# Softmax sums on GpSimd with one fp32 matmul per query chunk, ALiBi as exp bias only, and a quartered modulation

## The diff under test

Of the attention: the matmul of `P` with ones after each `PV` goes; GpSimd adds each `P` tile into `dacc` (fp32), and one fp32 matmul with ones per query chunk (`D`, now a step on the ring) gives the sums. `PV` writes two banks in turn. `D` is placed two tiles after the chunk's last. The extra matmul that put ALiBi into the scores of slopes 1/2 and 1/4 goes; exp now takes the whole of ALiBi as a bias per key, in pieces of `SPAN[h]` queries (128, 128, 256, then 512), and each head's scale is the plain one. A `P` buffer is free for the next exp only when GpSimd is done with it too.

Of the start: `w_ada` comes in four column quarters, in 1 MB pieces; the first four blocks of `x` are scaled and transposed between the pieces, their transposes are put back over `x` (`xT0`), and scale and shift are applied from there.

```diff
-        if k == LAST_K[j]:
-            yield 1.0, None
-            yield 0.0, ("D", j)
-            yield 1.5, None
-            yield 0.0, ("Y", j)
-            if j < 3:
-                yield 3.0, None
+        for jj in range(4):
+            if k == min(LAST_K[jj] + 2, 39):
+                if jj == 3:
+                    yield 3.0, None
+                yield 0.9, ("D", jj)
+                yield 1.5, None
+                yield 0.0, ("Y", jj)
...
-        if _s[0] in ("S", "L", "N", "GT", "BM", "MT", "GM"):
+        if _s[0] in ("S", "L", "N", "GT", "BM", "MT", "GM", "D"):
...
+        dacc = sb("dacc", [128, 512], F32)[:, :]
...
-        acc, o_ps, den_ps = PS[3], PS[6], PS[7]
+        acc, o_ps = PS[3], PS[6:8]
...
-        adaw = [hT_t[:, 8192 * i:8192 * (i + 1)].bitcast(F32) for i in range(4)]
+        adaw = [hT_t[:, 4096 * i:4096 * (i + 1)].bitcast(F32).rearrange("p (k n) -> p k n", k=2) for i in range(8)]
+        xT0 = RI[:, 0:16384].bitcast(F32).rearrange("p (t n) -> p t n", t=4)
...
         # sync engine: order of the loads at the start
-            for kh in range(16):
-                if kh >= 4:
-                    e.wait_ge(*v_ada.at(kh - 4, 1))
-                e.dma_start(out=adaw[kh % 4], in_=wada_d[kh * 128:(kh + 1) * 128, 0:4096]).then_inc(*d_ada[kh % 4].up(kh))
-                if kh == 3:
+            for n in range(32):
+                q, r = divmod(n, 8)
+                if n >= 8:
+                    e.wait_ge(*v_ada.at(n - 8, 1))
+                e.dma_start(out=adaw[n % 8], in_=wada_v[:, 2 * r:2 * r + 2, 1024 * q:1024 * (q + 1)]).then_inc(*d_ada[n % 8].up(n))
+                if n == 4:
                     for dst, src in ((identf, identf_d), (cbf[:, :], cbf_d), (pow2[:, :], pow2_d), (biasc, biasc_d), (bsh, bsh_d),
                                      (bsc, bsc_d), (g2, g2_d), (gains, gains_d)):
                         e.dma_start(out=dst, in_=src).then_inc(*d_const.up("all"))
-                if kh in (9, 11, 13, 15):
-                    load_x((kh - 9) // 2)
+                if n in (12, 14, 16, 18):
+                    load_x((n - 12) // 2)
...
         # GpSimd
+                    elif s[0] == "S":
+                        k = s[1]
+                        j, i, c0 = TILES[k]
+                        u = p - 1
+                        if p >= 9:
+                            e.wait_ge(*v_pm.at(u, k))
+                        else:
+                            e.wait_ge(*a_ring.at(RING[p, "S", k]))
+                        if i:
+                            e.wait_ge(*p_den.at(u, k - 1))
+                            e.tensor_tensor(out=dacc[:, c0:512], in0=dacc[:, c0:512], in1=Pt[k % 4][:, c0:512], op=ALU.add).then_inc(*p_den.up(u, k))
+                        else:
+                            if j:
+                                e.wait_ge(*t_ring.at(RING[p, "D", j - 1]))
+                            elif u:
+                                e.wait_ge(*t_ring.at(RING[p - 1, "D", 3]))
+                            e.tensor_copy(out=dacc, in_=Pt[k % 4]).then_inc(*p_den.up(u, k))
...
         # ScalarE, start
+            for dh in range(0, 16, 2):
+                e.wait_ge(*t_x.at(0, dh))
+                e.activation(out=xT0[:, :, dh * 128:(dh + 1) * 128], in_=PS[dh % 4].rearrange("p (t n) -> p t n", t=4),
+                             func=AF.Identity).then_inc(*a_x.up("T", dh))
-                    e.wait_ge(*t_x.at(G, dh))
-                    e.activation(out=hT[:, dh, G * 512:(G + 1) * 512], in_=PS[dh % 4], func=AF.Identity,
+                    e.wait_ge(*(t_x.at(G, dh) if G else a_x.at("T", dh)))
+                    src = PS[dh % 4] if G else xT0[:, :, dh * 128:(dh + 1) * 128]
+                    dst = hT[:, dh, G * 512:(G + 1) * 512]
+                    e.activation(out=dst if G else dst.rearrange("p (t n) -> p t n", t=4), in_=src, func=AF.Identity,
                                  bias=Shv[:, dh:dh + 1], scale=Avec[:, dh:dh + 1]).then_inc(*a_x.up(G, dh))
...
         # ScalarE, exp of the scores and reciprocal of the sums
                         if k >= 4:
                             e.wait_ge(*t_pv.at(a, k - 4))
+                            e.wait_ge(*p_den.at(a, k - 4))
                         elif a:
                             e.wait_ge(*t_pv.at(a - 1, k + 36))
+                            e.wait_ge(*p_den.at(a - 1, k + 36))
                         else:
                             e.wait_ge(*d_qs[k].at(28 + k))
-                        bcol = h * 21 + (i - 4 * j + 17)
-                        if h == 2 and c0 < 256:
-                            e.activation(out=Pt[k % 4][:, c0:256], in_=PS[n % 3][:, c0:256], func=AF.Exp, bias=biasc[:, bcol:bcol + 1], scale=1.0)
-                        cc = max(c0, 256) if h == 2 else c0
-                        if h == 2:
-                            bcol -= 2
-                        e.activation(out=Pt[k % 4][:, cc:512], in_=PS[n % 3][:, cc:512], func=AF.Exp, bias=biasc[:, bcol:bcol + 1],
-                                     scale=2.0 ** (-(h + 1)) if h < 2 else 1.0).then_inc(*a_ring.up(n))
+                        for r0 in range(0, 512, SPAN[h]):
+                            lo, hi = max(c0, r0), r0 + SPAN[h]
+                            if lo < hi:
+                                bcol = h * 22 + (i - 4 * j - r0 // 128 + 18)
+                                ins = e.activation(out=Pt[k % 4][:, lo:hi], in_=PS[n % 3][:, lo:hi], func=AF.Exp, bias=biasc[:, bcol:bcol + 1], scale=1.0)
+                        ins.then_inc(*a_ring.up(n))
                     elif s[0] == "D":
                         j = s[1]
-                        e.wait_ge(*t_pv.at(a, LAST_K[j]))
+                        n = RING[p, "D", j]
+                        e.wait_ge(*t_ring.at(n))
                         if j:
                             e.wait_ge(*v_y.at(a, j - 1))
                         elif a:
                             e.wait_ge(*v_y.at(a - 1, 3))
-                        e.activation(out=sd2, in_=den_ps, func=AF.Ln).then_inc(*a_den.up("ln", a, j))
-                        e.wait_ge(*a_den.at("ln", a, j))
+                        e.activation(out=sd2, in_=PS[n % 3], func=AF.Ln).then_inc(*a_ring.up(n))
...
         # VectorE, start
+            def accumulate(n):
+                q, r = divmod(n, 8)
+                part = adas[:, 1024 * q:1024 * (q + 1)]
+                e.wait_ge(*d_ada[n % 8].at(n))
+                for i in range(2):
+                    kh = 2 * r + i
                     if kh:
-                        e.wait_ge(*v_ada.at(kh - 1, hf))
-                        e.scalar_tensor_tensor(out=part, in0=w, scalar=sc[:, kh:kh + 1], in1=part, op0=ALU.mult, op1=ALU.add).then_inc(*v_ada.up(kh, hf))
+                        e.wait_ge(*(v_ada.at(n, 0) if i else v_ada.at(n - 1, 1)))
+                        e.scalar_tensor_tensor(out=part, in0=adaw[n % 8][:, i, :], scalar=sc[:, kh:kh + 1], in1=part, op0=ALU.mult,
+                                               op1=ALU.add).then_inc(*v_ada.up(n, i))
                     else:
-                        e.tensor_scalar(out=part, in0=w, scalar1=sc[:, 0:1], scalar2=None, op0=ALU.mult).then_inc(*v_ada.up(kh, hf))
+                        e.tensor_scalar(out=part, in0=adaw[n % 8][:, 0, :], scalar1=sc[:, 0:1], scalar2=None, op0=ALU.mult).then_inc(*v_ada.up(n, i))
+
+            def scale_x(tb):
+                e.wait_ge(*a_x.at("std", tb))
+                e.reciprocal(out=rstd[:, tb:tb + 1], in_=std[:, tb:tb + 1]).then_inc(*v_x.up("rstd", tb))
+                e.wait_ge(*v_x.at("rstd", tb))
+                e.tensor_scalar(out=xs[tb % 8], in0=xs[tb % 8], scalar1=rstd[:, tb:tb + 1], scalar2=None, op0=ALU.mult).then_inc(*v_x.up("xn", tb))
+
+            for n in range(32):
+                accumulate(n)
+                if n in (20, 21, 22, 23):
+                    scale_x(n - 20)
+                if n >= 24:
+                    dh = 2 * (n - 24) + 1
+                    e.wait_ge(*t_x.at(0, dh))
+                    e.tensor_copy(out=xT0[:, :, dh * 128:(dh + 1) * 128], in_=PS[dh % 4].rearrange("p (t n) -> p t n", t=4)).then_inc(*v_x.up("T", dh))
...
         # VectorE, attention
-                        e.tensor_tensor(out=dst, in0=o_ps, in1=sd2, op=ALU.mult).then_inc(*v_y.up(a, j))
+                        e.wait_ge(*t_pv.at(a, LAST_K[j]))
+                        e.tensor_tensor(out=dst, in0=o_ps[j % 2], in1=sd2, op=ALU.mult).then_inc(*v_y.up(a, j))
...
         # TensorE, start
+            def column_sums(q):
+                e.wait_ge(*v_ada.at(8 * q + 7, 1))
+                for j in range(8 * q, 8 * q + 8):
+                    ins = e.matmul(out=PS[6 + j // 16][:, j % 16:j % 16 + 1], lhsT=adas[:, j * 128:(j + 1) * 128], rhs=onesf[:, 0:1], start=True, stop=True)
+                ins.then_inc(*t_mod.up("T", q))
...
                 transposes(G)
+                if G == 0:
+                    column_sums(3)
...
         # TensorE, attention
```

(98 more changed lines are left out.)

9 lines of the change are left out of this document (6 added, 3 removed).

## What the kernel has to compute

```python
mod = silu(c) @ w_ada + b_ada                  # shift, scale, gate: 3 x 2048 columns
h = rms_norm(x, g_norm) * (1 + scale) + shift
proj = h @ w_in                                # q, k, v, z of 16 heads, and indexer q, k, w
# 8 heads A: each query attends to its top 256 keys by the indexer's score
# 8 heads B: own block of 256 keys (causal) and the 3 best past blocks
s = q @ k.T * 128 ** -0.5 - slope[h] * (t_query - t_key)   # slope 2^-(h+1)
p = softmax(masked(s))
y = (p @ v) * silu(z)
out = x + gate * (y @ w_out)
```

## Baseline

| What | Value |
|---|---|
| time, median of 3 (lowest to highest) | 2429.83 us (2401.06 to 2522.45) |
| profiled execution, its own time | 2406.94 us |
| its span, slowest core (all 8: 2386.4 to 2405.4) | 2405.4 us |
| TensorE matmul busy (PE) | 2105.9 us, 88% |
| ScalarE busy (ACT) | 1246.0 us, 52% |
| VectorE busy (DVE) | 1122.9 us, 47% |
| GpSimd busy (POOL) | 260.5 us, 11% |
| chain that ended last, TensorE's share | 76% |
| 440 to 550 us: PE, DVE, ACT, POOL busy | 105.73, 58.15, 73.83, 4.33 us of 110 |
| 1540 to 1650 us: PE, DVE, ACT, POOL busy | 107.27, 58.95, 59.81, 9.24 us of 110 |
| 2060 to 2130 us: PE, DVE, ACT, POOL busy | 54.96, 34.39, 36.69, 5.61 us of 70 |
| TensorE idle ahead of the PV matmul (L1077) | 68.3 us, of it 34.6 on the mask multiply |

### Profiler output for the unedited kernel

The page is one execution under the profiler, slowest core; times in us unless marked ns, Lnnn a source line. Parts: engine busy times, 40 slices in busy tenths (PEclk is TensorE's granted clock), DMA queues, the critical chain, the costliest instruction groups (busy, mean ns, idle before and its releaser), DMA issues.

```text
span 2405.4 us, 42551 instructions; the slowest of 8 cores (2386.4 to 2405.4 us)
## 1 busy us (share of the span) xinstructions
PE 2105.9 (88%) x13628; PEld 1125.1 (47%) x13628; DVE 1122.9 (47%) x1977; ACT 1246.0 (52%) x2314; POOL 260.5 (11%) x215
## 2 busy tenths in 40 slices
PE   0078979999999889999999898999999999959999
PEld 0065445555454445555454545555545555524444
DVE  5644031553436466564646383554654444471111
ACT  0145136666657666777767664555665655540000
POOL 0011110101010010101010010010010110042330
PEclk9999989999999999999999999999999999979999
DMA  9963431201111010211111022233342120056874
GB/s 314 340 208 119 103 86 36 65 23 49 38 45 45 21 49 23 62 28 43 45 45 40 21 60 63 84 107 88 88 115 62 50 57 19 1 175 174 219 205 137
DMA packets 245798, 213.64 MB, mean 89 GB/s; under 512 B 27089, under 2 KB 215761, under 8 KB 241489
## 3 DMA queue, kind: packets, MB, share of 16 engines
q1 hardware_dynamic: 231762, 189.93, 28.2%
q10 hardware_dynamic: 13824, 20.98, 2.4%
HBM read 185.71 MB, written 25.17 MB: 88 GB/s over the span
## 4 chain that ended last, share of the span: by engine, by line
PE 76%; ACT 7%; issue 6%; DMA 6%; DVE 4%; POOL 0%; ACTq 0%; SPq 0%; POOLq 0%; DVEq 0%
PE ps L1034 26%; PE ps L1030 8%; PE ps L1141 8%; PE ps L1077 5%; PE ps L1087 5%; PE ps L1098 5%; PE ps L1048 5%; PE ps L1078 4%; PE ps L972 4%; DMA hT<-w_ada 4%; PE ps L1059 2%; ACT P L645 1%; DMA stg<-w_out 1%; ACT M L688 1%; PE ps L1051 1%
## 5 line engine op out<-in xcount | busy, mean ns | idle before, releaser
L1034 PE MATMUL ps<-hT,W 128*128 128x512 bf16 x3072 | 721.8, 380 | 0.3 <-DVE RP L821 0.3
L645 ACT ACTIVATE P<-ps,small 128x512 bf16<-128x512 f32 (+3 forms) x640 | 377.7, 602 | 357.9 <-PE ps L1048 130.9
L1034 PEld LDWEIGHTS ps<-hT,W 128*128 128x128 bf16 x3072 | 297.3, 98 | 342.0 <-issue 3.3
L688 ACT ACTIVATE M<-ps 128x512 bf16<-128x512 f32 (+3 forms) x640 | 315.7, 531 | 123.9 <-PE ps L1087 111.4
L521 POOL CAST W<-stg 128x1024 bf16<-128x1024 f32 (+1 forms) x150 | 173.2, 1180 | 1708.5 <-PE ps L1034 1224.3
L854 DVE TENSOR_TENSOR P<-P,mask 128x512 bf16<-128x512 bf16 (+1 forms) x320 | 210.8, 681 | 198.3 <-ACT P L645 196.9
L1077 PE MATMUL ps<-P,RP 128*128 128x512 bf16 (+3 forms) x640 | 227.6, 356 | 68.3 <-DVE P L854 34.6
L889 DVE TENSOR_SCALAR_CACHE_REDUCE M<-RI,small 128x384 uint8<-128x384 f32 (+7 forms) x196 | 282.5, 1473 | 0.5
L1030 PE MATMUL ps<-W,hT 128*128 128x128 bf16 x4096 | 257.8, 224 | 17.4 <-ACT RP L680 17.4
L1030 PEld LDWEIGHTS ps<-W,hT 128*128 128x128 bf16 x4096 | 246.3, 101 | 36.3 <-issue 26.5
L1048 PE MATMUL ps<-RP 128*128 128x512 bf16 (+3 forms) x640 | 226.0, 355 | 13.5 <-ACT M L688 8.7
(11 more groups left out here) (119 smaller groups left out, 2154.4 us busy)
## 6 DMA issues: line engine op xcount, KB each, us to landing
stg<-w_in SPq DMA_DIRECT2D x144, 512.0 KB, 4.7
hT<-w_ada SPq DMA_DIRECT2D x16, 2048.0 KB, 22.5
M<-w_ada SPq DMA_DIRECT2D x64, 256.0 KB, 2.8
stg<-w_out SPq DMA_DIRECT2D x32, 512.0 KB, 7.5
M<-x SPq DMA_DIRECT2D x64, 256.0 KB, 5.0
out<-mask ACTq DMA_DIRECT2D x64, 256.0 KB, 5.1
RI<-x SPq DMA_DIRECT2D x10, 1024.0 KB, 17.6
mask<-x SPq DMA_DIRECT2D x4, 1024.0 KB, 9.4
```

The source lines that it names most:

```text
L645: e.activation(out=Pt[k % 4][:, cc:512], in_=PS[n % 3][:, cc:512], func=AF.Exp, bias=biasc[:, bcol:bcol + 1], scale=2.0 ** (-(h + 1)) if h ...
L688: e.activation(out=rts[nl % 3][:, 0:cw], in_=PS[n % 3][:, 0:cw], func=AF.Relu).then_inc(*a_ring.up(n))
L1034: ins = e.matmul(out=bank, lhsT=W[r][:, dh, :], rhs=hT[:, dh, i * 512:(i + 1) * 512], start=(dh == 0), stop=(dh == 15))
```

## On the chip

The kernel now needs 3.6% more time.

The changed kernel is slower: 2493.8 us median (2487.07 to 2569.02, 5 runs), a ratio of 1.0355 to the kernel before, 95% interval 1.0298 to 1.0412. The profiled execution took 2487.07 us, its span is 2485.5 us. In some executions of any kernel here the cores of a die show a lower granted clock and take longer; the ratios leave these out and the medians hold them, so the two can lie apart.

A forecast was written before the change was run, and what follows sets the result against it. TensorE was taken to bound the kernel where attention runs. From 2407 us: -80 net on TensorE, -15 at the start, +10 for exp, +8 for new waits, giving 2330 us, 8 times in 10 between 2275 and 2395.

The forecast's parts named there:

- The removed sum matmuls: Attention: the 640 matmuls of P with ones, taken from TensorE, were worth some 120 us.
- the second PV bank: Attention: PV writing two output banks was to take away a few short waits; no separate size given.
- TensorE bounds the kernel: Attention: TensorE busy 105.73 and 107.27 of 110 us in two stretches, so work removed shortens time nearly one for one.
- 80 us were counted for the attention: Net TensorE saving: sum matmuls some 120 us and ALiBi matmuls 30 removed, 64 fp32 matmuls of 69 us added.
- The ALiBi matmuls: Attention scores: removing 160 ALiBi matmuls from TensorE, at the price of a sum matmul, was worth 30 us.
- ScalarE's longer exp: Attention: exp in four pieces adds 0.76 us per full tile, some 25 us for each of four heads; charged 10 us.
- The start, with the modulation in quarters: Before the first projection: three quarters of column sums and transposes done earlier, part taken back by loads; counted -15 us.
- GpSimd's adds: Attention: 640 adds of about 1.2 us, some 39 us per head, with room in stages of about 130 and 95 us.
- The named risk: Attention: late GpSimd adds hold the four P buffers, exp and PV; 0.2 us per tile gives 128 us back, about 2440.

## Looking back

### Why the prediction was wrong

The forecast was 2330 us, faster by 3%, from TensorE work taken away; measured was 2493.8 us, a ratio of 1.0355. The main cause is the adds on GpSimd: with them and the waits on them left out, the kernel took 2417.86 us, 76 less. The second cause is the new order of the steps, with the sum step two tiles behind the chunk's last: with the old order put back as well, the kernel took 2382.6 us, 35 less. With the adds in, the old order brought less, 13 to 20 us in a single execution of 2473.95 us. The third is the gain itself: 2382.6 us, with sums left incomplete, is still 53 us above the forecast. The removed sum matmuls and the second PV bank were worth about 16 us, the step in ratio from 0.998 (sums on TensorE, old order) to 0.9912 (no adds, old order).

- TensorE bounds the kernel, so work taken from it shortens the time nearly one for one; 80 us were counted for the attention. Only in part. Without the adds and in the old order TensorE was busy for 2043.8 us in place of 2105.9, 62 less, and the time fell by 21. In the stages of heads A, without the adds, it held: the sums' net 51 us (120 less 69, the forecast's estimate) over 16 heads are about 26 for 8, and stages 8 to 15 fell from 720 to 696 us in the new order and 699 in the old. In stages 1 to 7, with the old order, they took 956 us against 955 with the sums on TensorE: nothing. TensorE's busy time fell there by 14 us (873.4 to 859.4) and its idle time grew by as much: ScalarE is 72% busy (684 of 955 us), and TensorE, sooner at its next step, waits for it. A busy share of 91% did not mean that each microsecond removed counts.
- The ALiBi matmuls, -30 us, and ScalarE's longer exp, +10 us. I had counted 25 us of ScalarE per head from the mean of 362 ns, but such pieces overlap (600 of them kept it busy for 175.9 us, 293 ns each), and its busy time grew by 12 to 13 us per head. Even so, with the sums put back on TensorE, where the two and the start are all that is left of the change, the ratio was 0.998 (0.9944 to 1.0015). TensorE's busy time was 19 us lower (2105.9 to 2087.1) where 30 were forecast, and where exp goes in pieces TensorE's longer waits took the gain back. In the four stages that the two touch TensorE's idle time grew by 4 to 6 us each; together these stages took 467 us before and 466 us with the sums back on TensorE (138.5, 140.8, 96.6 and 90.4).
- The start, with the modulation in quarters, -15 us. With the change whole, the first projection began at 154.1 us against 154.76: nothing. The column sums no longer stand in the way (3.56 us in place of 13.80), but the last product of `w_ada` on VectorE ended at 143.2 us against 121.8. Within the last quarter VectorE's pairs of products start 3.2 us apart, with a copy of the transposes between them, and no transfer is waited for: the path that the transposes were put on was VectorE's. The products also cost more in narrower pieces: 60 of 1024 columns kept VectorE busy for 77.7 us, 30 of 2048 before for 69.2.
- GpSimd's adds, counted as free because "there is room for that". This is the step that failed first: the adds stood at nothing in the sum and cost 76 us. The room was there (938 us busy of 2485), but the adds slowed the engine on the path: the multiply of two SBUF tiles went from 792 to 985 ns, the narrow one from 290 to 753, and VectorE's busy time in stages 8 to 15 from 378 to 497 us. These stages took 746 us with the adds and 696 without, and in them PV waited 79.6 us for the multiply with the adds, 46.4 without. The last head's adds also held GpSimd's queue before the output weights: the output waited 26.4 us for them, 9.7 without the adds, and the stretch behind stage 15 took 317 us against 294.
- The named risk, that the adds hold the P buffers. Right in the direction and wrong in the mechanism: with adds that read another tile and exp free of GpSimd, the ratio was 1.0349, and stages 8 to 15 took 740 us, only 6 less. A time over 2% slower was given a chance of 0.06, too small. The risk's own sum was off too: 128 us on top of 2330 are 2458, not about 2440.
- The order of the steps was not in the sum at all. In five of the stages 1 to 7 it put ScalarE's silu, with two table loads of 1.28 us, between the last score tile and its PV. In stage 4 TensorE stood 4.04 us and then ran at a granted clock of 0.57 over 7 us. With the old order put back (no adds in either) no gap above 3 us was left there, and stages 1 to 7 fell from 988 to 956 us. The Trainium skill, "TensorE: Matmul & The Clock Gate", section "HAM oscillation — how this bites in real kernels", tells of a kernel whose waits between bursts of matmuls lower the clock each time; the trace agrees: the granted clock was 0.94 in the 6.5 us that hold the gap of 4.04 us and 0.57 in the 7 us behind it.

Of the adds' 50 us in stages 8 to 15, 33 are PV's longer wait for the multiply and about 6 the hold on the P buffers, in part the same time. Two kernels that hold no P buffer separate the slow multiply best. With GpSimd adding a constant tile, the multiply took 1005 ns and PV waited 75.7 us for it in these stages; with GpSimd doing two one-input copies of that tile per step, it took 822 ns and PV waited 51.9 us. That kernel gained only 14 us in these stages, 740 to 726, because TensorE's sum step then waited 14.9 us for the late GpSimd. Open stays the exact share of contention: no run left the adds in and made the multiply fast. In stages 1 to 7 the silu's gaps stand in the five stages that lost most, 4.4 to 6.6 us each; the silu's place was not tried alone, and the other two stages lost 2.0 and 2.4 us without such a gap.

### What to carry to other kernels

An engine with idle time is not free: ask which instructions of the engine on the path read SBUF beside it, and price those at the slower rate, here 985 ns in place of 792. When a change touches a list from which the order of all engines is made, compare what stands between each producer and its consumer before and after; here two table loads of 1.28 us in that place made a gap of 4 us, with 7 us at a granted clock of 0.57 behind it. A helper engine's queue may also hold work that the next phase waits for; putting that ahead of the filler is the obvious next step here, and was not tried.

### What the runs showed of the hardware that was not expected

- GpSimd's add of two inputs (1.27 us for 512 columns) slowed VectorE's two-SBUF-input operations: 792 to 985 ns (mask multiply, 512 columns), 290 to 753 ns (128 columns), 745 to 1133 ns (the gate columns' multiply-add). Without the adds the 512-column multiply took 745 ns and the multiply-add 820 ns. Operations with one input in PSUM kept 748 and 692 ns. With copies of one input on GpSimd, busy for 1016 us in place of 938, the multiply took 784 to 822 ns and the gate's multiply-add 954 ns: less, not nothing.
- The narrow operations lost more, not less: from before to after the 128-column multiply lost 463 ns, the 512-column one 193 ns. Without the adds they took 350 and 745 ns.
- The granted clock of the whole run was 0.979 before and 0.958 after on the slowest core; by stretches it fell from 0.96 to 0.94 at the start, from 0.99 to 0.97 in stages 1 to 7, and from 0.93 to 0.88 behind stage 15, where TensorE waited longer.
